# Ten of twelve input projections placed ahead of the first transform in an eight-core hybrid encoder layer

### What is the reference?

```python
xn = rmsnorm(x, g_mix)
z = xn @ w_in                                  # 1024 -> 3*384 + 256 + 384
b_gate, c_gate, h, u_f, u_p = split(z)
y_a = short_gated_conv(b_gate, c_gate, h, w_conv)
y_b = fourier_mix(u_f, w_fourier)              # fft over tokens and over each head
y_c = multiscale_pool(u_p, w_pool, pool_scale)
x = x + concatenate([y_a, y_b, y_c]) @ w_out
x = x + swiglu(rmsnorm(x, g_ffn), w1, w3, w2)
return rmsnorm(x, g_final)
```

### What was edited?

The TensorE program runs `z(0)` to `z(9)` ahead of `transform(0)`, with the norm factors between `z(3)` and `z(4)` as before, and `z(10)` and `z(11)` after `transform(7)`. Projections 4, 5 and 6 use banks 0, 1 and 2, which the transforms take over once they are evacuated. The halo columns load as four quarters in place of two halves, the last two issued after the first weight tile has landed. The first four weight tiles are split in two halves each. The loads, and the work of ScalarE and VectorE, are put in an order that goes with it; two of the output weights' splits move ahead of the last projections, and 18 products in place of 22 run at the start to warm up TensorE.

```diff
 BW = P + 2
 MW = EXT - 2 * HALO
 ZB = 4
+Z_BANK = (4, 5, 6, 7, 0, 1, 2, 6, 4, 5, 6, 7)
+Z_AHEAD = 10
 POOL_BLOCKS = [(0, 0), (1, 0), (0, 1), (1, 1), (2, 1), (1, 2), (2, 2)]
...
 EDGE = 8
 CONSTS = tuple((a, a + n) for n, a in zip((P, KT, 3 * CT, CT, CT, 2 * CT * EDGE),
                                              (0, P, P + KT, P + KT + 3 * CT, P + KT + 4 * CT, P + KT + 5 * CT)))
-WARM = 22
+WARM = 18
+HALVED = 4
 OUT_ROWS = (0, 1, 2, 5, 6, 7, 3, 4)
...
     ps = m.stack.enter_context(nc.psum_tensor("ps", [P, 8, 512], F32))
-    ext_ld, fold_ld, w_ld = m.sems("ext_ld", 2), m.sems("fold_ld", XF), m.sems("w_ld", ZR)
+    ext_ld, fold_ld, w_ld = m.sems("ext_ld", 4), m.sems("fold_ld", XF), m.sems("w_ld", ZR)
     wf_ld, wo_ld, wp_ld = m.sems("wf_ld", FC), m.sems("wo_ld", KT), m.sem("wp_ld")
     const_ld, mixc_ld, tab_ld, xm_ld, gffn_ld, gfin_ld = (
         m.sem(f"{n}_ld") for n in ("const", "mixc", "tab", "xm", "gffn", "gfin"))
...
         kind = Z[i][0]
         if kind == POOLZ:
-            return ps[:, ZB + i % 4, 0:COLS]
+            return ps[:, Z_BANK[i], 0:COLS]
         width = BW if kind == BZ else CW
-        return ps[:, ZB + i % 4, 0:2 * width].rearrange("p (s c) -> p s c", s=2)
+        return ps[:, Z_BANK[i], 0:2 * width].rearrange("p (s c) -> p s c", s=2)
     TRIG_FIRST = (0, 2, 4)
     TRIG_PARTS = (slice(0, 2), slice(2, 4), slice(4, NF))
+
+    def w_parts(i):
+
+        return (slice(0, 4), slice(4, KT)) if i < HALVED else (slice(0, KT),)
+
+    def parts_below(i):
+        return i + min(i, HALVED)
     def w13_slot(f):
...
                          ).then_inc(trig_ld[part], 16)
         def x_load(part):
-            k = slice(4 * part, 4 * part + 4)
+            k = slice(2 * part, 2 * part + 2)
             sp.dma_start(x_raw[:, k, :], t["x_cols"][:, k, :]).then_inc(ext_ld[part], 16)
         def w13_load(f):
...
         x_load(0)
         x_load(1)
         sp.wait_ge(w_ld[0], 16)
+        x_load(2)
+        x_load(3)
+        sp.wait_ge(ext_ld[0], 16)
         w_load(1)
+        sp.wait_ge(ext_ld[1], 16)
         w_load(2)
-        sp.wait_ge(ext_ld[0], 16)
+        sp.wait_ge(ext_ld[3], 16)
+        trig_load(0)
+        trig_load(1)
+        w_load(3)
         fold_load(0)
-        sp.wait_ge(ext_ld[1], 16)
-        trig_load(0)
-        w_load(3)
-        sp.wait_ge(fold_ld[0], 16)
-        fold_load(1)
-        trig_load(1)
         w_load(4)
-        sp.wait_ge(w_ld[0], 32)
-        fold_load(2)
         trig_load(2)
         w_load(5)
+        fold_load(1)
+        w_load(6)
+        w_load(7)
+        fold_load(2)
+        w_load(8)
+        w_load(9)
         fold_load(3)
-        w_load(6)
+        w_load(10)
         fold_load(4)
-        w_load(7)
+        w_load(11)
         fold_load(5)
-        w_load(8)
         fold_load(6)
         sp.dma_start(dft[:, :, :], t["dft"]).then_inc(mixc_ld, 16)
         sp.dma_start(wf[:, :, :], t["w_fourier"]).then_inc(mixc_ld, 16)
-        w_load(9)
         fold_load(7)
         wf_load(0)
         wf_load(1)
         sp.dma_start(wp[:, :, :], t["wp"].rearrange("p (k c) -> p k c", c=P)).then_inc(wp_ld, 16)
         wo_load(0)
-        w_load(10)
         wo_load(1)
         wo_load(2)
-        w_load(11)
         wo_load(3)
         sp.dma_start(tab[:, :, :, :], t["turn"].to_broadcast([P, 4, 2, P])).then_inc(tab_ld, 16)
         wo_load(4)
...
         nc.gpsimd.memset(power[:, 1:4:2], 0.5)
         nc.gpsimd.memset(eps, EPS).then_inc(consts_set, 1)
         pool.wait_ge(consts_set, 2)
+        fold_ratio(0)
         pool.wait_ge(ess, 1)
         nc.gpsimd.tensor_tensor(rs_e[:, :], ss_e[:, :], minus_half[:, 0:1].broadcast_to([P, ET]), ALU.pow).then_inc(ers, 1)
-        for j in range(NF):
+        for j in range(1, NF):
             fold_ratio(j)
         for n in range(2):
             row_power(ss_n, rs_n, n, nsum, nrs)
...
             nc.scalar.activation(junk[0:src.shape[0], n % 2, 0:src.shape[1]], src, ACT.Square, scale=D ** -0.5,
                                  accum_out=ss).then_inc(squared, 1)
-        def fold_square(j):
+        def fold_square(j, sides=range(2)):
             act.wait_ge(fold_ld[j % XF], 16 * (j // XF + 1))
             if j == 0:
                 act.wait_ge(feps, 1)
-            for side in range(2):
+            for side in sides:
                 square(FOLD_SQ + 2 * j + side, xfold[:, j % XF, side, :], ss_f[:, j, side:side + 1])
         def trig_scaled(j):
...
         def w_split(i):
             act.wait_ge(w_ld[i % ZR], 16 * (i // ZR + 1))
-            nc.scalar.activation(w_hi[i % ZR][:, :, :], w_raw[i % ZR][:, :, :], ACT.Copy).then_inc(whi, 1)
+            for k in w_parts(i):
+                nc.scalar.activation(w_hi[i % ZR][:, k, :], w_raw[i % ZR][:, k, :], ACT.Copy).then_inc(whi, 1)
         def wf_split(c):
             act.wait_ge(wfg, c + 1)
...
                 ins.then_inc(means, 1)
         def x_hi(k):
-            act.wait_ge(ext_ld[k // 4], 16)
+            act.wait_ge(ext_ld[k // 2], 16)
             if k == 0:
                 act.wait_ge(const_ld, 16)
             nc.scalar.activation(xT_hi[:, k, :], x_raw[:, k, :], ACT.Copy, scale=g_col[:, k:k + 1]).then_inc(ehi, 1)
...
         for k in range(KT):
             x_hi(k)
         w_split(1)
+        x_squares()
         w_split(2)
-        x_squares()
+        w_split(3)
+        w_split(4)
         fold_square(0)
-        w_split(3)
+        w_split(5)
         trig_scaled(0)
+        spread_rs()
+        w_split(6)
         fold_square(1)
-        spread_rs()
-        for i in range(NF):
-            if i:
-                trig_scaled(i)
-            w_split(i + 4)
-            if Z[i + 2][0] == HZ:
-                first_tap(i + 2)
-            if Z[i + 2][0] == BZ:
-                conv_hi(Z[i + 2][1])
-            if i in (2, 4):
-                pool_means(i // 2 - 1)
-            if i + 2 < NF:
-                fold_square(i + 2)
-            if i == 7:
+        first_tap(4)
+        w_split(7)
+        trig_scaled(1)
+        w_split(8)
+        conv_hi(0)
+        w_split(9)
+        fold_square(2)
+        first_tap(7)
+        pool_means(0)
+        for j in range(NF):
+            if j == 0:
+                conv_hi(1)
+            if j in (1, 2):
+                w_split(9 + j)
+            if j == 2:
+                pool_means(1)
+            if j + 3 < NF:
+                fold_square(j + 3)
+            if j + 2 < NF:
+                trig_scaled(j + 2)
+            if j == 7:
                 act.wait_ge(mix_mm, 1)
                 nc.scalar.activation(mix[:, :, :, :], mix_ps, ACT.Copy).then_inc(mix_h, 1)
         wf_split(0)
+        wo_split(0)
+        wo_split(1)
         first_tap(10)
         for side in range(2):
             at_split(side)
         wf_split(1)
-        for i in range(CT):
-            wo_split(i)
+        wo_split(2)
         conv_hi(2)
         for o in range(CT):
             act.wait_ge(p_mm, CT)
...
                                            op0=ALU.mult, op1=(ALU.add, ALU.subtract)[side]).then_inc(fsum, 1)
         def w_split(i):
-            dve.wait_ge(whi, i + 1)
-            split_lo(w_lo[i % ZR][:, :, :], w_raw[i % ZR][:, :, :], w_hi[i % ZR][:, :, :]).then_inc(wlo, 1)
+            for n, k in enumerate(w_parts(i)):
+                dve.wait_ge(whi, parts_below(i) + n + 1)
+                split_lo(w_lo[i % ZR][:, k, :], w_raw[i % ZR][:, k, :], w_hi[i % ZR][:, k, :]).then_inc(wlo, 1)
         def wf_gain(c):
             dve.wait_ge(wf_ld[c], 16)
...
         x_sum()
         w_split(3)
         x_mean()
+        w_split(4)
+        x_diag()
+        w_split(5)
+        for i in range(3):
+            evacuate(i)
+        w_split(6)
+        evacuate(3)
+        evacuate(4)
         fold_sum(0, 0)
-        x_diag()
         fold_sum(0, 1)
-        for i in range(NF):
-            if i + 1 < NF:
-                fold_sum(i + 1, 0)
-            if i == 0:
-                evacuate(0)
-            w_split(i + 4)
-            if i + 1 < NF:
-                fold_sum(i + 1, 1)
-            if i == 0:
-                evacuate(1)
-                evacuate(2)
-            if Z[i + 2][0] == BZ:
-                conv_lo(Z[i + 2][1])
-            if i < 7:
-                evacuate(i + 3)
-            if i == 1:
-                pool_sums(0)
-            elif i == 3:
+        w_split(7)
+        evacuate(5)
+        w_split(8)
+        pool_sums(0)
+        evacuate(6)
+        evacuate(7)
+        w_split(9)
+        fold_sum(1, 0)
+        fold_sum(1, 1)
+        evacuate(8)
+        conv_lo(0)
+        for j in range(NF - 2):
+            if j in (1, 2):
+                w_split(9 + j)
+            fold_sum(j + 2, 0)
+            fold_sum(j + 2, 1)
+            if j == 0:
+                evacuate(9)
+                conv_lo(1)
+            elif j == 1:
                 pool_sums(1)
-            elif i == 5:
+            elif j == 2:
                 pool_rest()
         wf_gain(0)
```

(26 more changed lines are left out.)

### Where does the old version spend its time?

The page is one execution under the profiler, slowest core; times in us unless marked ns, Lnnn a source line. Parts: engine busy times, 40 slices in busy tenths (PEclk is TensorE's granted clock), DMA queues, the critical chain, the costliest instruction groups (busy, mean ns, idle before and its releaser), DMA issues.

```text
span 312.0 us, 4449 instructions; the slowest of 8 cores (309.5 to 312.0 us)
## 1 busy us (share of the span) xinstructions
PE 297.1 (95%) x1790; PEld 265.1 (85%) x1790; DVE 203.9 (65%) x264; ACT 163.5 (52%) x250; POOL 16.4 (5%) x30
## 2 busy tenths in 40 slices
PE   8698999999989999999999999999999999999990
PEld 8697999999978888988888888888888888888880
DVE  0765989877699576777755565566666565555335
ACT  2775497923683334865555544444555545553223
POOL 0004124120000000000000000000000000000001
PEclk9799999999999999999999999999999999999998
DMA  6979997999968505555555555554444444510003
GB/s 157 306 257 284 309 357 283 280 326 326 292 196 289 211 40 166 172 202 202 208 199 204 202 202 204 202 202 195 170 168 169 170 170 186 207 50 1 2 0 136
DMA packets 14277, 61.62 MB, mean 198 GB/s; under 512 B 1456, under 2 KB 1840, under 8 KB 11440
## 3 DMA queue, kind: packets, MB, share of 16 engines
q1 hardware_dynamic: 13968, 60.97, 56.6%
q10 hardware_dynamic: 288, 0.36, 0.4%
HBM read 60.28 MB, written 1.05 MB: 197 GB/s over the span
## 4 chain that ended last, share of the span: by engine, by line
PE 82%; DVE 6%; DMA 5%; ACT 2%; issue 2%; POOL 1%; SPq 0%; DVEq 0%; POOLq 0%
PE ps L1007 24%; PE ps L1009 12%; PE ps L263 11%; PE ps L264 11%; PE ps L265 11%; PE ps L951 8%; DMA x_raw<-in_x_cols 3%; PE ps L987 2%; DMA w_raw<-in_wz 2%; PE ps L995 1%; DVE wo_lo L259 1%; ACT junk L442 1%; DVE w_lo L259 1%; DVE at_lo L259 1%; POOL pw_f L415 1%
## 5 line engine op out<-in xcount | busy, mean ns | idle before, releaser
L259 DVE TENSOR_TENSOR w_lo<-w_raw,w_hi 128x1024 fp32r<-128x1024 f32 (+1 forms) x56 | 92.0, 1644 | 54.9 <-ACT w_hi L538 30.0
L1007 PE MATMUL ps<-xf,w_hi 128*128 128x512 f32 x320 | 113.8, 398 | 0.0
L1009 PE MATMUL ps<-xf,w_lo 128*128 128x256 f32 x320 | 89.8, 281 | 0.0
L1007 PEld LDWEIGHTS ps<-xf,w_hi 128*128 128x128 f32 x320 | 60.1, 188 | 14.7
L1009 PEld LDWEIGHTS ps<-xf,w_lo 128*128 128x128 f32 x320 | 60.4, 189 | 0.8
L608 ACT ACTIVATE g<-ps 128x256 f32<-128x256 f32 x44 | 16.3, 375 | 49.3 <-PE ps L1009 48.4
L530 ACT ACTIVATE w_hi<-w_raw 128x2048 fp32r<-128x2048 f32 x22 | 41.9, 1903 | 0.0
L264 PE MATMUL ps<-w_lo,h_hi 128*128 128x512 f32 x88 | 34.5, 392 | 0.0
L263 PE MATMUL ps<-w_hi,h_hi 128*128 128x512 f32 x88 | 34.5, 392 | 0.0
L265 PE MATMUL ps<-w_hi,h_lo 128*128 128x512 f32 x88 | 34.2, 389 | 0.0
L263 PE MATMUL ps<-xT_hi,w_hi 128*128 128x264 f32 (+2 forms) x96 | 29.3, 305 | 3.9 <-DVE xT_lo L635 2.9
(11 more groups left out here) (109 smaller groups left out, 368.6 us busy)
## 6 DMA issues: line engine op xcount, KB each, us to landing
w_raw<-in_w SPq DMA_DIRECT2D x22, 1024.0 KB, 6.7
w_raw<-in_w SPq DMA_DIRECT2D x22, 512.0 KB, 4.5
xfold<-in_x_fold SPq DMA_DIRECT2D x8, 1024.0 KB, 8.0
w_raw<-in_wz SPq DMA_DIRECT2D x12, 512.0 KB, 7.7
wo_raw<-in_wo SPq DMA_DIRECT2D x8, 512.0 KB, 13.8
x_raw<-in_x_cols SPq DMA_DIRECT2D x2, 616.0 KB, 9.6
wfour_raw<-in_wfour SPq DMA_DIRECT2D x2, 512.0 KB, 9.6
xm<-in_x_own SPq DMA_DIRECT2D x1, 1024.0 KB, 18.0
```

Source lines behind the costliest of these rows:

```text
L259: return nc.vector.tensor_tensor(out, whole, hi.bitcast(F32), ALU.subtract)
L1007: nc.tensor.matmul(out.rearrange("p n q t -> p (n q t)"), hi[:, k, :], xf[:, k, :, :, :].rearrange("p n q t -> p (n q t)"), start=(k == 0) ...
L1009: ins = nc.tensor.matmul(out[:, :, 0, :], lo[:, k, :], xf[:, k, :, 0, :], start=False, stop=(k == KT - 1))
```

### How long did it take before?

| what | value |
|---|---|
| time, median of 2 (314.45 to 314.72) | 314.59 us |
| profiled execution, its own time | 313.8 us |
| its span on the slowest core | 312.0 us (cores 309.5 to 312.0) |
| PE busy | 297.1 us (95%) |
| DVE busy | 203.9 us (65%) |
| ACT busy | 163.5 us (52%) |
| HBM read | 60.28 MB |

### What happened to the run time?

The kernel now needs 4.5% more time.

| | before | changed |
|---|---|---|
| time, median (10 and 3 executions) | 314.6 us | 328.5 us |
| time of the profiled execution | 313.8 us | 328.5 us |
| its span on the slowest core | 312.0 us | 326.7 us |
| spans of the eight cores | 309.5 to 312.0 us | 314.8 to 326.7 us |
| ratio of the times | | 1.0446, 95% interval 1.0415 to 1.0477 |

The change makes the kernel slower by 4.5%, about 14 us.

What follows compares the result with a forecast made beforehand. The prediction held that TensorE sets the pace in the first 94 us, where the change acts. From 314.6 us it took 3.0 at the start and 1.4 at the end, added 2.0 for refills: 312.2 us, range 309.5 to 316.0.

Steps and rivals of the forecast that it cites:

- 3.0 us won at the start: Before and among the first projections: first projection ends perhaps 1.5 us sooner, those behind it gain another 1.5 us.
- 1.4 us at the end: At the first output weights: two are split ahead of the last projections, so TensorE's wait of 1.4 us goes.
- 2.0 us lost between: At projections in a row: stalls for weight-buffer refills, up to 2.1 us at a reuse, taken as 2.0 us in all.
- the diff changes only the order of TensorE's work: Across TensorE's program: amount of work unchanged, so nothing to win beyond its waits and half clock, 7.0 us at most.
- its list: TensorE's waits in the first 94 us: 1.0 us split weights, 2.9 us before the first projection, 1.4 us output weights.
- a ring of three buffers: Weight buffers under projections in a row: 5.9 us to refill, 8.0 us needed for a load and two splits.
- half clock at the start: TensorE's early stretch: a granted 0.83 over ten microseconds loses about 1.7 us of work, counted among the possible gains.
- way to the other side: All seven buffer reuses wait, 5.0 us, and gaps drop the clock, 1.7 us: 316.9 us; slower by over 2%, chance 0.04.
- The transforms should run dense: Transforms after the projections: with three fold tiles ready they run without waits; no time was put on it.

### Why was the prediction wrong?

The forecast was 312.2 us, no measurable change: 3.0 us won at the start, 1.4 us at the end, 2.0 us lost between. The kernel took 328.5 us against 314.6 us (ratio 1.0446, 1.0415 to 1.0477).

**The main cause, which no term of the sum held.** The prediction said that the diff changes only the order of TensorE's work. It also changes the order on GpSimd and VectorE: it put the first fold tile's ratio ahead of the halo columns' norms on GpSimd, and the split of weight tile 4 ahead of their diagonal on VectorE. TensorE, which takes the diagonal (the matrix by which it spreads the norm factors) behind the fourth projection as before, stood 4.8 us for it at 26.7 us. In the kernel before it had waited 0.9 us there, a wait that the prediction left out of its list. Behind the stop the clock was granted at 0.66 over ten microseconds: two thirds of that stretch at 1.2 instead of 2.4 GHz. With these two orders put back, and nothing else, the kernel took 321.1 us (one execution) where, run beside it, the changed kernel took 327.3 us and the kernel before 314.8 us: 6.1 of 12.4 us came back. The prediction followed TensorE's order and the transfers; it put the chain from the norms' sums through GpSimd and VectorE to TensorE at nothing, though the diff moves both links. The page "TensorE: Matmul & The Clock Gate" of the Trainium skill (section "Architectural detail: the array is 16× 32×32, not 1× 128×128") says that ScalarE and VectorE take their instructions strictly first in, first out, and so does each of GpSimd's cores. The trace agrees: the power started at 29.9 us, with its input there since 23.8 us, as soon as the fold ratio ahead of it was done.

**The waits for split weights: 2.0 us forecast, 6.3 us measured (1.0 us before).** The forecast came from a ring of three buffers with 5.9 us to refill and 8.0 us needed. (Before, a buffer had 16.6 us, three transforms and two projections, and not the 13.0 us that the prediction counted; no term hangs on it.) In the changed kernel the ring did bite, but behind the stop. The loads of weight tiles 7 and 8 waited for a buffer until 38.3 and 41.2 us, when the projections held up by the diagonal had freed them. The queue had stood still meanwhile, and the second of these loads took 9.28 us where the sum had priced one at 5.67 us; 4.0 of the 6.3 us stood before these two projections. With five buffers and the stop left in, the waits for split weights fell to 2.0 us at most on every core, in runs with a lower clock for every kernel.

Once the norm factors were free the waits stayed at 4.4 to 6.3 us, but the ring was no longer their cause. Five buffers in place of three left the time as it was (321.6 and 321.1 us, one execution each): weight tiles 4, 5 and 6 reached ScalarE no sooner with five, at up to 27, 31 and 36 us, from a queue that moved 311 to 331 GB/s in 20 to 40 us. What held them was the megabytes of fold tiles and transform tables issued ahead of them. With the same bytes in an order that puts each weight tile first (and five buffers, free norm factors), the waits fell to between 0.9 and 2.9 us on the eight cores and the time to 317.7 us. The page "DMA: Bandwidth & Descriptors" of the Trainium skill (section "Queues, rings and completion order") says that each DMA engine consumes a ring's descriptors in order, though a later one may finish its write before an earlier one. The trace agrees with the order: with three buffers and free norm factors, weight tile 4, issued at 21.2 us behind a fold tile of 16.0 us, landed at 27.2 us, and that fold tile within 9.9 us of its issue.

**The clock.** The prediction counted 1.7 us of half clock at the start as something to win, and named the gaps dropping the clock again only as the way to the other side. The slow stretch at the start did go (0.83 to 1.00 in 10 to 20 us), but an estimated 7 us were lost later on the slowest core, where 0.93 was granted over the first 100 us. In the same execution the core that kept 1.00 had a span of 314.8 us, 11.9 us shorter than the slowest; it was busy 6.2 us less with the same products and waited 5.7 us less.

**The start: 3.0 us forecast, 0.3 us measured.** The first quarter of the halo columns did land 2.2 us sooner, but the third projection ended, and the norms' sums began, at 22.87 us instead of 23.16 us. The gain went back in three waits for later quarters (2.4 us) and one of 1.3 us for the second weight tile, which was now loaded only after the first quarter.

**The end: 1.4 us forecast, 1.6 us measured.** The 1.4 us for the first output weights are gone; between the last projection and the end the changed kernel is 1.6 us shorter (99.6 to 326.7 us, before 83.3 to 312.0 us).

**"The transforms should run dense": wrong.** A transform waited 2.0 us for its scaled table, 0.6 to 2.5 us on the eight cores. The trace names the fold tile behind it: ScalarE sat 3.88 us until it landed.

```profile
81.35 1.06 ACT L454 ACTIVATE junk<-xfold 128x1025 bf16<-128x1025 f32 x1 [3.88 <-DMA xfold<-in_x_fold]
```

A load of a later fold tile waits until VectorE's sums have freed a buffer, and SyncE stood 18.4 us in all for those sums; the six projections that stood between the transforms before, and could have covered such a wait, are gone. No run took this wait away, so its price in time stays open. Open too is how the last 3 us, which were left with the loads in the better order, divide between it, the start and a stretch at 0.66 on that run's slowest core.

The strongest way to the other side had been priced at 316.9 us, from a ring that is late at all seven reuses and 1.7 us of clock. Its direction was that of the result, and a late ring and a lower clock were part of it. But it had no late norm factors, which stood ahead of both, and its price, 2.3 us, was about a sixth of the loss.

### What carries over to other kernels?

When work moves earlier on one engine, follow each of its inputs back through every in-order engine and list what stands ahead of each link in the new order; an item that waits for a transfer, placed ahead of a short link, turns into a stop of the whole kernel. Taking two such items out of the way was worth 6.1 us here, and more buffers on top of that nothing. Price a load by the bytes issued ahead of it in its queue, and test that by changing their order before adding buffers. Count also what one wait in the issuing engine holds back: here a load that waited for its buffer kept a fold tile behind it whose buffer was free, and the queue moved 2 GB/s for eight microseconds. And count a stop of some microseconds on TensorE at more than its length where the granted clock falls behind it.

### What was not expected of the hardware?

A stop of 4.8 us was followed by a stretch of ten microseconds granted at 0.66, an estimated 3.4 us of work. Six more cores of that execution stopped for 4.0 to 6.3 us at the same place and were granted 0.66 to 0.83 in that stretch, while the one that stopped for 2.7 us kept 1.00; so cores with the same program were busy 6.2 us longer or shorter. In another group of runs all eight cores, with the kernel before as well, were granted less in the mean over the span, and the kernel before took 326.8 instead of 314.6 us. A trace from there, of the changed kernel with the order on GpSimd put back, shows 0.81 in 60 to 80 us, in which TensorE was busy throughout. What set the lower clock there stays open.

```profile
60.00:70.00 10.00, 10.00 (x78) 10.00 (x77) 8.66 (x13) 7.96 (x15) 3.76 (x5) 0.81 0.92 256
70.00:80.00 10.00, 10.00 (x78) 10.00 (x77) 6.10 (x6) 3.10 (x6) 1.69 (x4) 0.81 0.99 316
```
